# S5 skip term added in PSUM instead of on VectorE, and the constants' ring slot given back by TensorE

## The chip, the core and the metric

The program runs on one core of one Trainium2 chip. The metric is the device time of one execution in microseconds (us), and for a kernel it is the median of its runs. Engines are named as in the profile: PE is TensorE's matrix multiply, PEld its weight load, DVE is VectorE, ACT is ScalarE, POOL is GpSimd, SP is SyncE, which here issues most of the DMAs (SPq in the rows).

## What is computed

The reference is two layers of a backbone: adaLN-modulated norm, a token mixer, and a product-key retrieval over experts. The mixer has two branches; the change is in the first, an S5 diagonal state-space layer with 32 groups of 16 channels and 64 complex states a group:

```python
def _s5(u, uc, B_re, B_im, C_re, C_im, d_skip, ...):
    d = d_skip.astype(f32).reshape(SSM_GROUPS, SSM_GROUP)
    def drive(tg):
        return jnp.einsum('blgi,gpi->blgp', tg.astype(jnp.complex64), b_in)
    def readout(h, tg):
        y = jnp.einsum('blgp,gip->blgi', h, c_out).real + d * tg
        return y.reshape(y.shape[0], y.shape[1], SSM_WIDTH)
    ...
    h_f = _s5_scan(bu, *fwd, hc_f[:, -1])
    h_b = flip(_s5_scan(flip(bu), *bwd, hc_b[:, 0]))
    y = readout(h_f + h_b, ug)
```

The term `d * tg` is the skip: every channel's input times its own factor is added to the output.

## The kernel before

**The S5 part.** The kernel cuts the sequence of 512 tokens (256 context, 256 latent) into 64 chunks of 8 tokens. Inside a chunk the state-space layer is a short convolution: 15 matrices of 16x16 per group, one for each distance from -7 to 7, called taps. Between chunks the states go through a scan. The skip is the diagonal matrix diag(d) added to the tap of distance 0. In each layer the 32 groups are done in four rounds of 8 groups (`S5_ITER`, index `i`; `n = 4 * l + i`), and the steps of a round are functions that each engine's program calls in an order written out by hand. All waits are semaphores.

**A round, step by step.** SP loads the round's constants (`s5_bc`, 512 KB: eight 128-column blocks, B and C with their real and imaginary parts) into a slot of the ring. The ring has four slots; `load` waits until the slot's `used` count says that its last reader is done. DVE multiplies the constants with powers of the eigenvalues: `kernel_in` (tile `qk`) and `kernel_out` (tile `gk`). PE transposes `qk` (`weights`, line 940), ACT copies it to `wk`, and PE's `drive` makes the chunk inputs; DVE's `states` scans them and writes `hx`. PE's `taps` multiplies the constants in the ring slot with `gk` into PSUM bank 6: per half `g2`, for each of the three position blocks (112, 16 and 112 columns wide), a real and an imaginary product for each of four groups `j`. The four groups write four different 32-partition strips. The block of 16 columns at position 7 is distance 0. ACT's `taps_out` copies bank 6 to the tile `kbar`; DVE's `skip` adds the diagonal into `kbar` (two instructions, one for each half). SP's `taps` writes `kbar` to DRAM (`k_scratch`) and reads it back eight times, shifted, as the Toeplitz tile `mk`. PE's `read` then adds three products: `mk` with the chunk inputs, and `gk` with `hx` twice. ACT applies GELU, and `columns` transposes back.

**Who gives the ring slot back.** The skip's first instruction increments `used` for the constants' slot, its second increments `kbar_ready`, on which SP's `taps` waits:

```python
dve.wait_ge(k_copied, n + 1)
...
last.then_inc((used[(u + 4 * i) % RING], kbar_ready)[g2], 1)
```

**Order of the steps.** Beside the S5 rounds, PE does the side projections (`side(0..2, i)`, twelve in a layer, with weights that also come through the ring). In layer 0 these are three times as much work on PE (every fp32 operand split in a high and a low part), and DVE makes the low parts (`side_low`, line 1885, tile `elo`) and ACT the high parts (`side_high`, line 1413, tiles `wX` and `wA`). PE's order in a round is, in layer 0: drive, side 0, read, chunks of the next round, side 1, weights, columns, weights, side 2, taps of the next round; in layer 1: drive, side 0, side 1, read, chunks, columns, weights, taps of the next round, weights, side 2. DVE's order in layer 1 is, from the second round on: `kernel_in(i + 1)`, `states(i)`, `phases(i + 1)`, `kernel_out(i + 1)`, `skip(i + 1)`. SP's order is: load of the constants of round i + 1, then `taps(i)`, then the next side weights; so `k_scratch` is issued right behind the load of the next constants.

Of the kernel before, what the change touches and what calls it, by code (L numbers as in the profile page):

```python
# [22 lines left out]
P = 128  # L23
DM = 1024
KD = DM // P
# [216 lines left out]
def build_program(nc, a, until=None):  # L242
    stages = STAGES if until is None else STAGES[:until]
    ctx = ExitStack()
    with ctx:
# [3 lines left out]
        def sem(name):  # L249
# [28 lines left out]
        mcst = sb("mcst", [P, M_N], on=mix)  # L278
        cond0 = sb("cond0", [P, KD, 32], on=mix)
        mcol = sb("mcol", [P, 48], on=mix)  # L280
# [179 lines left out]
        q_ready, g_ready, w_ps, w_copied = sem("q_ready"), sem("g_ready"), sem("w_ps"), sem("w_copied")  # L460
        k_ps, k_copied, kbar_ready, k_out, m_in = (
            sem("k_ps"), sem("k_copied"), sem("kbar_ready"), sem("k_out"), sem("m_in"))
        u2_ps, u2_copied, s_ps, s_taken, hx_ready = (
# [118 lines left out]
        def _(sp):  # L582
# [66 lines left out]
            for st in stages:  # L649
# [13 lines left out]
                elif kind == "s5":  # L663
                    def taps(i):

                        n = 4 * l + i
                        sp.wait_ge(kbar_ready, n + 1)
                        scratch = a["k_scratch"][n]
                        sp.dma_start(scratch, kbar[:, :, :]).then_inc(k_out, 16)
                        sp.wait_ge(k_out, 16 * (n + 1))  # L670
                        for b in range(T8):
                            src = scratch.rearrange("(j r) g x -> r g j x", j=4)[0:16, :, :, 16 * b:16 * b + P]
                            dst = mk[16 * b:16 * b + 16, :, :].rearrange("p (g j) x -> p g j x", g=2)
                            sp.dma_start(dst, src).then_inc(m_in, 16)
# [124 lines left out]
        def _(pe):  # L799
# [39 lines left out]
            for st in stages:  # L839
# [75 lines left out]
                elif kind == "s5":  # L915
# [27 lines left out]
                    def taps(i):  # L943

                        n, v = 4 * l + i, u + 4 * i
                        pe.wait_ge(g_ready, n + 1)
                        pe.wait_ge(yn_ready, n)
                        for g2 in range(2):
                            for pos, at, w, kern in ((0, 16, 112, B_BRE), (7, 128, 16, B_RE), (8, 0, 112, B_FRE)):
                                for c in range(2):  # L950
                                    for j in range(4):
                                        g = 4 * g2 + j
                                        b_ = ring[:, v % RING, (kern + c) * P + 16 * g:(kern + c) * P + 16 * g + 32]
                                        o = g2 * 256 + 16 * pos
                                        last = mm(ps[32 * j:32 * j + 32, 6, o:o + w], b_, gk[:, c, g, at:at + w],
                                                  c == 0, c == 1)
                        last.then_inc(k_ps, 1)

# [401 lines left out]
        def _(act):  # L1360
# [76 lines left out]
            for st in stages:  # L1437
# [68 lines left out]
                elif kind == "s5":  # L1506
# [22 lines left out]
                    def taps_out(i):  # L1529

                        n = 4 * l + i
                        act.wait_ge(k_ps, n + 1)
                        act.wait_ge(k_out, 16 * n)
# [299 lines left out]
        def _(dve):  # L1833
# [59 lines left out]
            for st in stages:  # L1893
# [106 lines left out]
                elif kind == "s5":  # L2000
# [65 lines left out]

                    def skip(i):

                        n = 4 * l + i
                        dve.wait_ge(k_copied, n + 1)  # L2070
                        for g2 in range(2):
                            d = par[:, N_D + 2 * n + g2:N_D + 2 * n + g2 + 1]
                            k0 = kbar[:, g2, 112:128]
                            last = v.scalar_tensor_tensor(k0, cst[:, C_DIAG:C_DIAG + 16], d, k0, ALU.mult, ALU.add)
                            last.then_inc((used[(u + 4 * i) % RING], kbar_ready)[g2], 1)

# [38 lines left out]
                    kernel_in(0)  # L2115
                    kernel_out(0)
                    if not l:
                        side_low(0)
                    skip(0)
                    for i in range(S5_ITER):  # L2120
# [12 lines left out]
                        if ahead:  # L2133
                            kernel_out(i + 1)
                            if not l:
                                side_low(3 * i + 3)
                            skip(i + 1)
                elif kind == "ret":
# [472 lines left out]
```

## Time and profile before

| | us |
|---|---|
| median of 3 runs (lowest to highest) | 3045.65 (3042.7 to 3051.29) |
| the profiled execution | 3050.62 |
| its span, first to last instruction | 3048.8 |
| of it, S5 and retention of layer 0, window 142 to 380 | 238 |
| of it, S5 of layer 1, window 1971 to 2138 | 167 |
| PE busy in the span | 2809.0 (92%) |
| DVE busy | 2353.7 (77%) |
| ACT busy | 1400.0 (46%) |

The profile is of one execution. Its page gives the busy time of each engine; the chain of waits follows the work that ended last back from the end, and what does not lie on it costs nothing. The experts stage is one piece of the chain, 1063.46 us of PE matmuls in layer 0 and 632.40 us in layer 1; the change touches neither. A timeline row gives start, duration and, in brackets, the idle time before it with what ended it. TensorE's granted clock is 1.00 at 2.4 GHz and 0.50 at 1.2 GHz. An fp32 matmul stands in the trace as two matmul instructions.

### The profile page before, as it was taken

How to read it: one execution, taken by the hardware profiler on the slowest of the kernel's cores; microseconds unless marked ns; L12 is line 12 of the kernel's file. 1: busy time of each engine (PE TensorE's matmuls, PEld its weight loads, DVE VectorE, ACT ScalarE, POOL GpSimd, SP SyncE). 2: the span in 40 equal slices, each digit the busy share in tenths (PEclk: the TensorE clock that was granted, in tenths of full speed). 3: DMA queues.
4: the chain of work that ended last, by engine and by line, in shares of the span. 5: the costliest groups of instructions: out<-in, count | busy, mean ns of one | idle time of the engine just before them, and what ended most of it. 6: DMA issues, size and time to landing. Idle time of an engine off the chain costs nothing.

```text
span 3048.8 us, 51549 instructions
## 1 busy us (share of the span) xinstructions
PE 2809.0 (92%) x18001; PEld 2468.0 (81%) x18001; DVE 2353.7 (77%) x4588; ACT 1400.0 (46%) x2214; POOL 317.4 (10%) x384
## 2 busy tenths in 40 slices
PE   6999999768899999999999998979874999999998
PEld 5778877547899999999999997868863888888887
DVE  5488555899977777777777776686679999888887
ACT  4343531218744444444444444322524766666664
POOL 0000000006311111111111110000003200000010
PEclk9999999779999999999999999989986999999999
DMA  6522232653478787887777774233340488888886
GB/s 242 205 89 91 91 106 100 276 209 126 151 254 298 252 290 257 289 287 262 252 250 253 254 256 151 89 95 118 124 146 28 170 319 313 317 317 314 322 307 223
DMA packets 164629, 647.32 MB, mean 212 GB/s; under 512 B 15632, under 2 KB 49584, under 8 KB 125232
## 3 DMA queue, kind: packets, MB, share of 16 engines
q1 hardware_dynamic: 135520, 434.15, 41.2%
q0 software_dynamic: 29008, 211.86, 18.8%
q8 instruction: 59, 0.97, 0.1%
q14 instruction: 42, 0.34, 0.0%
HBM read 626.12 MB, written 19.79 MB: 212 GB/s over the span
## 4 chain that ended last, share of the span: by engine, by line
PE 78%; DVE 17%; DMA 2%; ACT 2%; issue 1%; SPq 0%; DVEq 0%; ACTq 0%
PE ps L803 77%; DVE hot L2391 3%; DVE hot L2386 1%; DVE hot L2389 1%; DMA ring<-in_w_mod 1%; DVE loP L1945 1%; DVE topi L2281 1%; DVE topi L2289 1%; DVE sc L2283 1%; DVE top L2286 0%; DVE top L2278 0%; PE ps L940 0%; DVE gst L2099 0%; DVE elo L1879 0%; DVE rs L1845 0%
## 5 line engine op out<-in xcount | busy, mean ns | idle before, releaser
L803 PE MATMUL ps<-h2a,ehi 128*128 128x384 f32 x2048 | 521.7, 335 | 1.4 <-DVE elo L2401 1.4
L1807 ACT ACTIVATE ehi<-ring 128x1024 fp32r<-128x1024 f32 x256 | 271.5, 1060 | 360.5 <-PE ps L803 360.1
L2436 DVE TENSOR_TENSOR elo<-ring,ehi 128x1024 fp32r<-128x1024 f32 x256 | 313.2, 1223 | 106.7 <-ACT ehi L1807 106.6
L803 PEld LDWEIGHTS ps<-h2a,ehi 128*128 128x128 f32 x2048 | 373.1, 188 | 11.7 <-DVE elo L2401 1.9
L803 PE MATMUL ps<-h2b,ehi 128*128 128x192 f32 x2048 | 346.6, 272 | 1.8 <-DVE elo L2401 1.8
L742 POOL DMA_INDIRECT gbuf<-in_expert_rows,gidx x192 | 181.7, 946 | 1583.7 <-DVE yg L2424 1466.9
L803 PE MATMUL ps<-h2a,elo 128*128 128x384 f32 x1024 | 343.7, 336 | 0.0
L803 PEld LDWEIGHTS ps<-h2b,ehi 128*128 128x128 f32 x2048 | 320.0, 191 | 13.2 <-DVE elo L2401 2.1
L2401 DVE TENSOR_TENSOR elo<-ring,ehi 128x1024 fp32r<-128x1024 f32 x256 | 312.0, 1219 | 8.4 <-ACT ehi L1780 8.4
L803 PE MATMUL ps<-h2b,elo 128*128 128x192 f32 x1024 | 280.9, 274 | 0.0
L1780 ACT ACTIVATE ehi<-ring 128x1024 fp32r<-128x1024 f32 x256 | 269.0, 1052 | 6.7 <-DMA ring<-in_experts 6.7
L2424 DVE SCALAR_TENSOR_TENSOR yg<-gbuf,gw,yg 128x1024 f32<-128x1024 f32 x192 | 245.8, 1280 | 25.0 <-ACT gw L1801 25.0
L803 PE MATMUL ps<-ehi,wB 128*128 128x512 f32 x768 | 241.2, 395 | 0.3 <-DVE wB L2456 0.3
L803 PE MATMUL ps<-ehi,whA 128*128 128x512 f32 x768 | 238.7, 391 | 0.0
L803 PE MATMUL ps<-ehi,wlA 128*128 128x512 f32 x768 | 238.0, 391 | 0.0
L803 PE MATMUL ps<-elo,whA 128*128 128x512 f32 x768 | 237.9, 391 | 0.0
L2414 DVE SCALAR_TENSOR_TENSOR gbuf<-gbuf,h2n 128x1024 f32<-128x1024 f32 x192 | 234.1, 1219 | 0.0
L803 PEld LDWEIGHTS ps<-h2b,elo 128*128 128x128 f32 x1024 | 196.5, 192 | 0.0
L803 PEld LDWEIGHTS ps<-h2a,elo 128*128 128x128 f32 x1024 | 192.2, 188 | 0.0
L1817 ACT ACTIVATE actA<-ps 128x384 f32<-128x384 f32 x128 | 63.0, 492 | 275.6 <-PE ps L803 275.6
L803 PE MATMUL ps<-hot 128*128 128x128 f32 x1152 | 155.1, 287 | 32.2 <-ACT hot L1767 26.0
L803 PEld LDWEIGHTS ps<-hot 128*128 128x128 f32 x1152 | 141.6, 195 | 46.1 <-issue 43.9
(401 smaller groups left out, 5375.9 us busy)
## 6 DMA issues: line engine op xcount, KB each, us to landing
ring<-in_experts SPq DMA_DIRECT2D x512, 512.0 KB, 5.2
ring<-in_w_mod SPq DMA_DIRECT2D x48, 1024.0 KB, 7.7
ring<-in_w_side SPq DMA_DIRECT2D x24, 1024.0 KB, 5.0
ring<-in_w_front SPq DMA_DIRECT2D x12, 1024.0 KB, 6.4
ring<-in_w_merge SPq DMA_DIRECT2D x16, 768.0 KB, 4.2
ring<-in_w_q SPq DMA_DIRECT2D x12, 1024.0 KB, 5.0
gate_scratch<-spill SPq DMA_DIRECT2D x48, 256.0 KB, 2.0
gateA<-gate_scratch SPq DMA_DIRECT2D x4, 3072.0 KB, 20.9
```

Of the source, the lines that this page charges most:

```text
L742: pool.indirect_dma_start(gbuf[:, k % 2, :], None, a[f"expert_rows{l}"], bass.IndirectOffsetOnAxis(gidx[:, at:at + 1], 0)).then_inc(gather ...
L803: return pe.matmul(out, w, x, start=start, stop=stop, **k)
L1780: act.activation(ehi[:, k % 2, :], ring[:, (u + k) % RING, 0:DM], ACT.Copy).then_inc(uhi_ready, 1)
L1807: act.activation(ehi[:, 2 + k % 2, :], ring[:, (u + k) % RING, DM:2 * DM], ACT.Copy).then_inc(vhi_ready, 1)
L1817: act.activation(actT[:, k % 2, :], ps[:, 6 + k % 2, 0:dense_tokens(l)], ACT.Gelu).then_inc(act_ready, 1)
L1945: last = v.scalar_tensor_tensor(by_four(loP[:, k, :], s_), by_four_of(scaled(l, k, s_)), modT[:, l, 0, k, side:side + 1], by_four(hiP[:, k ...
L2281: v.max_index(i_[:, 0:8], t_[:, 0:8], a_)
L2391: v.tensor_tensor(hot[:, g, 0, :, :], row.unsqueeze(1).to_broadcast([P, 4, P]), idxT[:, 0, 4 * n:4 * n + 4].unsqueeze(2).to_broadcast([P, ...
L2401: v.tensor_tensor(elo[:, r, 0:DM], ring[:, r, 0:DM], ehi[:, k % 2, :].bitcast(F32), ALU.subtract).then_inc(ulo_ready, 1)
L2414: v.scalar_tensor_tensor(rows, rows, 1.0, h2n[:, :], ALU.mult, ALU.mult, accum_out=ga[:, at]).then_inc(dot_ready, 1)
L2424: v.scalar_tensor_tensor(yg[:, :], gbuf[:, n % 2, DM:2 * DM], gw[:, at], yg[:, :], ALU.mult, ALU.add).then_inc(acc_done, 1)
L2436: v.tensor_tensor(elo[:, r, DM:2 * DM], ring[:, r, DM:2 * DM], ehi[:, 2 + b, :].bitcast(F32), ALU.subtract).then_inc(vlo_ready, 1)
```

## The change

The diagonal is made once in a layer for all rounds: DVE writes `dsk` (128x256: for each round and half of both layers a 128x16 block, the diagonal pattern `cst[:, C_DIAG...]` times the channel's factor in `par`), between `kernel_out(0)` and the first `side_low`. It stands in the memory of `cond0`, whose last reader is PE's work before `mod_col`. PE's `taps` waits for it (`d_ready`) and, behind the real and imaginary products of the 16-column block, adds a third product for each of the four groups: the identity's 32 columns with `dsk`, eight matmuls a round. The last product of `taps` increments `used` for the constants' slot, ACT's `taps_out` waits on that count in place of `k_ps`, and SP's `taps` waits on ACT's copy (`k_copied`). DVE's `skip` is gone.

```diff
-        cond0 = sb("cond0", [P, KD, 32], on=mix)
+        lend = ExitStack()
+        cond0 = sb("cond0", [P, KD, 32], on=lend)
+        lend.close()
+        dsk = sb("dsk", [P, 2 * DEPTH * S5_ITER, 16], on=mix)
...
                     def taps(i):
...
-                        sp.wait_ge(kbar_ready, n + 1)
+                        sp.wait_ge(k_copied, n + 1)
...
                         pe.wait_ge(g_ready, n + 1)
+                        pe.wait_ge(d_ready, l + 1)
                         pe.wait_ge(yn_ready, n)
...
-                                                  c == 0, c == 1)
-                        last.then_inc(k_ps, 1)
+                                                  c == 0, c == 1 and pos != 7)
+                                if pos == 7:
+                                    for j in range(4):
+                                        o = g2 * 256 + 16 * pos
+                                        mm(ps[32 * j:32 * j + 32, 6, o:o + 16], ident[:, 32 * j:32 * j + 32],
+                                           dsk[:, 2 * n + g2, :], False, True)
+                        last.then_inc(used[v % RING], 1)
...
                     def taps_out(i):
...
-                        act.wait_ge(k_ps, n + 1)
+                        unit_used(act, u + 4 * i)
...
-                    def skip(i):
-
-                        n = 4 * l + i
-                        dve.wait_ge(k_copied, n + 1)
-                        for g2 in range(2):
-                            d = par[:, N_D + 2 * n + g2:N_D + 2 * n + g2 + 1]
-                            k0 = kbar[:, g2, 112:128]
-                            last = v.scalar_tensor_tensor(k0, cst[:, C_DIAG:C_DIAG + 16], d, k0, ALU.mult, ALU.add)
-                            last.then_inc((used[(u + 4 * i) % RING], kbar_ready)[g2], 1)
+                    def skips():
+
+                        dve.wait_ge(mod_col, 2)
+                        v.tensor_tensor(dsk[:, :, :], cst[:, C_DIAG:C_DIAG + 16].unsqueeze(1).to_broadcast([P, 16, 16]),
+                                        par[:, N_D:N_D + 16].unsqueeze(2).to_broadcast([P, 16, 16]), ALU.mult).then_inc(d_ready, 1)
...
                     kernel_out(0)
+                    skips()
                     if not l:
                         side_low(0)
-                    skip(0)
...
-                            skip(i + 1)
```

The first place is DVE at the start of layer 0's S5 stage, behind `kernel_out(0)`, in the kernel before:

```order
L2059 TENSOR_TENSOR gk<-gk,scr 128x8x16 [waits dve_own]
L2060 SCALAR_TENSOR_TENSOR gk<-gk,scr 128x8x16
L1885 TENSOR_TENSOR elo<-ring,wX 128x2048 [waits swh_ready,g_ready]
L2074 SCALAR_TENSOR_TENSOR kbar<-cst,par,kbar 128x16 [waits k_copied]
L2074 SCALAR_TENSOR_TENSOR kbar<-cst,par,kbar 128x16
L2081 MEMSET scr 128x8
L2082 COPY scr<-r 128x8x63
L2085 MEMSET gst 128x16 [waits s_ps,table_ready]
```

and in the changed kernel:

```order
L2067 TENSOR_TENSOR gk<-gk,scr 128x8x16 [waits dve_own]
L2068 SCALAR_TENSOR_TENSOR gk<-gk,scr 128x8x16
L2078 TENSOR_TENSOR dsk<-cst,par 128x256 [waits mod_col,g_ready]
L1893 TENSOR_TENSOR elo<-ring,wX 128x2048 [waits swh_ready]
L2085 MEMSET scr 128x8
L2086 COPY scr<-r 128x8x63
L2089 MEMSET gst 128x16 [waits s_ps,table_ready]
```

The two `kbar` instructions went away, and `dsk` came in ahead of `elo`, directly behind the instruction that sets `g_ready`.

The second place is PE at the same point, `taps(0)` of layer 0 between the two `weights` (L940); before:

```order
L940 MATMUL ps<-cst,qk 128x128 x7
L803 MATMUL ps<-gk,ring 32x112 [waits yn_ready,g_ready,mod_out]
L803 MATMUL ps<-gk,ring 32x112 x7
L803 MATMUL ps<-gk,ring 32x16 x8
L803 MATMUL ps<-gk,ring 32x112 x16
L803 MATMUL ps<-gk,ring 32x16 x8
L803 MATMUL ps<-gk,ring 32x112 x8
L940 MATMUL ps<-cst,qk 128x128 [waits w_copied,q_ready]
```

and in the changed kernel:

```order
L942 MATMUL ps<-cst,qk 128x128 x7
L805 MATMUL ps<-gk,ring 32x112 [waits d_ready,yn_ready,g_ready,mod_out]
L805 MATMUL ps<-gk,ring 32x112 x7
L805 MATMUL ps<-gk,ring 32x16 x8
L805 MATMUL ps<-dsk,cst 32x16 x4
L805 MATMUL ps<-gk,ring 32x112 x16
L805 MATMUL ps<-gk,ring 32x16 x8
L805 MATMUL ps<-dsk,cst 32x16 x4
L805 MATMUL ps<-gk,ring 32x112 x8
L942 MATMUL ps<-cst,qk 128x128 [waits w_copied,q_ready]
```

Two rows of four products came in behind the narrow ones, and the first product waits for `d_ready` too. All eight rounds change in this way.

The third place is DVE in layer 1 between `kernel_out(2)` and `kernel_in(3)`; before:

```order
L2060 SCALAR_TENSOR_TENSOR gk<-gk,scr 128x8x16
L2074 SCALAR_TENSOR_TENSOR kbar<-cst,par,kbar 128x16 [waits k_copied,g_ready]
L2074 SCALAR_TENSOR_TENSOR kbar<-cst,par,kbar 128x16
L2035 TENSOR_TENSOR qk<-ring,pw 128x1024 [waits w_ps,unit_in1]
L2036 TENSOR_TENSOR scr<-ring,pw 128x1024
```

and in the changed kernel:

```order
L2067 TENSOR_TENSOR gk<-gk,scr 128x8x16 [waits dve_own]
L2068 SCALAR_TENSOR_TENSOR gk<-gk,scr 128x8x16
L2043 TENSOR_TENSOR qk<-ring,pw 128x1024 [waits w_ps,unit_in1,g_ready]
L2044 TENSOR_TENSOR scr<-ring,pw 128x1024
L2045 TENSOR_TENSOR qk<-ring,pw 128x1024
```

The wait for ACT's copy of the taps is gone from DVE; what is left there is the wait for the constants in the ring (`unit_in1`).

## Rows read from the trace of the kernel before

**Rows 1.** The page: the chain of waits, shares of the span by engine.
```profile
PE 78%; DVE 17%; DMA 2%; ACT 2%; issue 1%; SPq 0%; DVEq 0%; ACTq 0%
```

**Rows 2.** Chain of waits, layer 0, first round: start, duration.
```profile
147.28 2.80 PE ps L803 x87
...
151.94 1.03 ACT wk L1526
...
157.89 0.10 DVE gst L2090
```

**Rows 3.** Timeline, same stretch: DVE, weight load and ACT before the scan.
```profile
146.90 0.28 DVE L2060 SCALAR_TENSOR_TENSOR gk<-gk,scr 128x128 f32<-128x128 f32 x1
147.26 2.29 DVE L1885 TENSOR_TENSOR elo<-ring,wX 128x2048 fp32r<-128x2048 f32 x1
147.25 2.43 PEld L803 LDWEIGHTS ps<-gk,ring 128*32 128x32 f32 x96 [3.36 <-issue]
157.22 0.61 ACT L1519 ACTIVATE tab<-phase 128x512 f32<-128x512 f32 x1
2172.16 0.43 DVE L2242 TENSOR_TENSOR mt<-mt,pj 128x256 f32<-128x256 f32 x1
```

**Rows 4.** Windows on PE: busy, instructions present, clock; two pairs, then all engines.
```profile
246.15:246.16 0.01, 0.01 (x12) 1.00 0.00 0
246.15:246.27 0.12, 0.12 (x26) 1.00 0.00 0
2013.83:2013.84 0.01, 0.01 (x8) 0.50 0.00 0
2013.83:2014.00 0.17, 0.17 (x20) 0.50 0.00 0
148.20:150.10 1.90, 1.90 (x57) 1.57 (x49) 1.35 (x1) 0.00 (x0) 0.00 (x0) 0.52 0.00 0
```

**Rows 5.** Chain of waits, layer 0, second round.
```profile
203.01 0.47 ACT kbar L1535
203.51 0.25 DVE kbar L2074
...
204.14 5.26 DMA k_scratch<-kbar
```

**Rows 6.** Timeline, layer 0: last part of `states`, first of `read`.
```profile
215.05 0.69 DVE L2110 TENSOR_TENSOR hx<-scr 64x512 f32<-64x512 f32 x1
216.43 0.44 PE L803 MATMUL ps<-mk,u 128*64 128x128 f32 x4 [1.04 <-DMA mk<-k_scratch]
261.52 0.44 PE L803 MATMUL ps<-mk,u 128*64 128x128 f32 x4 [0.49 <-DVE hx L2110]
```

**Rows 7.** Timeline of PE, layer 1: taps of two rounds, matmuls behind two reads.
```profile
1974.99 1.99 PE L803 MATMUL ps<-gk,ring 128*32 128x112 f32 x96
2013.03 3.64 PE L803 MATMUL ps<-gk,ring 128*32 128x112 f32 x96 [7.10 <-DVE gk L2060]
2044.27 1.11 PE L803 MATMUL ps<-cst,pj 128*64 128x64 f32 x32
2083.16 1.13 PE L803 MATMUL ps<-cst,pj 128*64 128x64 f32 x32
```

**Rows 8.** Chain of waits, layer 1, from the third round's taps on.
```profile
2044.49 1.23 DVE gk L2055
...
2053.03 3.59 PE ps L803 x96
...
2057.59 3.86 DMA ring<-in_s_bc
```

**Rows 9.** Timeline of DVE, layer 1: end of `kernel_out(0)`, start of `kernel_out(3)`.
```profile
1973.70 0.28 DVE L2060 SCALAR_TENSOR_TENSOR gk<-gk,scr 128x128 f32<-128x128 f32 x1
2084.13 1.22 DVE L2055 TENSOR_TENSOR gk<-ring,pw 128x1024 f32<-128x1024 f32 x1
```

**Rows 10.** Timeline of PE, clock low: matmuls that take the whole array, one behind another.
```profile
150.02 1.88 PE L940 MATMUL ps<-cst,qk 128*128 128x128 f32 x8
```

More of the change, by code:

```diff
@@ L460, in build_program @@
         q_ready, g_ready, w_ps, w_copied = sem("q_ready"), sem("g_ready"), sem("w_ps"), sem("w_copied")
-        k_ps, k_copied, kbar_ready, k_out, m_in = (
-            sem("k_ps"), sem("k_copied"), sem("kbar_ready"), sem("k_out"), sem("m_in"))
+        d_ready, k_copied, k_out, m_in = sem("d_ready"), sem("k_copied"), sem("k_out"), sem("m_in")
         u2_ps, u2_copied, s_ps, s_taken, hx_ready = (
```

## The prediction

> **What bounds the kernel now.** I read the page's chain of waits first: 78% of the span is PE, 17% DVE, 2% DMA, 2% ACT [rows 1]. The two expert stages are 1,696 us of that chain and the change leaves them alone. It can act only in the two S5 stages, 238 and 167 us long, so I went through the chain there round by round, and then asked the timelines which of several nearly simultaneous events ends each wait. The removed `skip` is on the chain at two of eight rounds only.
>
> In layer 0 the first round is led by `taps(0)`: PE waits for `gk`, then taps, `weights`, ACT's copy to `wk`, one conversion and the tables on ACT, and only then DVE's scan [rows 2]. ACT's last table ends at 157.83, the scan starts at 157.89 [rows 2, 3]. In the second round the chain goes through the skip: ACT's `kbar` copy ends at 203.48, the skip's first instruction starts at 203.51, `k_scratch` is issued at 204.14, lands 5.26 us later, and PE's `read` starts at 216.43 after 1.04 us idle, ended by `mk` [rows 5, 6]. In rounds three and four `read` waits 0.49 us for `hx` instead; one of the two rows is shown [rows 6]. In layer 1 rounds two and four begin behind DVE work, and in the third the chain runs taps, `kbar`, skip, load of the constants, `kernel_in` [rows 8].
>
> **The new products (x).** Each round gets eight matmuls, 16 instructions in the trace, between products of the same shape: 128 rows, 32 columns, 16 wide. What does one such instruction add? The windows count the instructions that are present: between 246.16 and 246.27 fourteen more come in, 7.9 ns each, at the high clock; between 2013.84 and 2014.00 twelve more, 13.3 ns each, at the low one [rows 4]. The four strips evidently run side by side, since each instruction lasts far longer than that. So x is 16 x 7.9 = 0.13 us at 2.4 GHz and 16 x 13.3 = 0.21 us at 1.2 GHz. The low end is nothing, if they fill time that PE spends on finishing the wide ones. The high end is the mean over all taps, 1.99 / 96 = 21 ns and 3.64 / 96 = 38 ns [rows 7], which is 0.33 and 0.61 us; those means are mostly wide products, so I take the windows' value.
>
> The rounds' clocks: the first taps of layer 0 take 2.80 us, between the two levels, with the clock down to 0.52 from 148.2 on [rows 2, 4]; I give them 0.20. The next three, and the first of layer 1 (1.99 us), run at the high clock: 4 x 0.13 = 0.52. The last three of layer 1 run at the low one (3.64 us in the row shown, 3.59 and 3.64 in the two others) [rows 7, 8]: 3 x 0.21 = 0.63. PE's taps precede the next `drive` in every round, in the first rounds through `weights` and ACT, so all of it lies on the path: 0.20 + 0.52 + 0.63 = **+1.35 us**. (In layer 1, `read` and `kernel_out` follow PE without a gap; in layer 0, `read` follows `hx`, and `hx` follows `drive`.)
>
> The Trainium skill speaks against exactly such products: "TensorEngine Tiling (Array Packing)", Instruction Overhead, says that each matmul has some 60 cycles of overhead, so that a very narrow one lasts as long as one of 60. The narrow instructions of this trace come in every 7.9 ns, less than 60 cycles of the high clock, 25 ns, so the rule as a spacing isn't borne out here. By the rule, as an estimate, x would be 0.40 and 0.80 us.
>
> **Making `dsk` (d).** In layer 0 it goes ahead of `elo`, right behind the `gk` instruction that releases the taps. That instruction ends at 147.18, PE's weight load starts at 147.25 and `elo` at 147.26 [rows 3]. `dsk` starts where `elo` did; no row has its operands, but one of the same size and engine, 128x256 fp32, takes 0.43 [rows 3]. So it ends at 147.69 and PE starts 0.07 later, at 147.76, half a microsecond later: **+0.50 us**, with nothing to cover it, as PE's queue is empty there. What is late next: taps, `wk`, ACT's tables, scan, `read`, all one chain. `elo` moves by under 0.4 us and has slack, since its reader comes after `drive`. In layer 1 `gk` is done at 1973.98 and PE is busy with `weights` until taps start at 1974.99 [rows 7, 9]; `dsk` is ready at about 1974.45. Nothing; without that cover it would cost the same 0.5.
>
> **What the shorter route gives back.** (a) The skip's own time, two instructions of 0.25 at eight rounds, is DVE time ahead of a scan that waits for `drive` anyway. Nothing, apart from the routes below.
>
> (b) Layer 0, second round. SP no longer waits for DVE, and the load of the next constants, which stands ahead of `k_scratch` on SP's queue, is already issued when PE ends its taps. `k_scratch` follows ACT's copy directly, at 203.53 instead of 204.14, so 0.61 us earlier [rows 5]; or more, since it no longer travels right behind a 512 KB load. ACT's copy there waits for a conversion, not for PE, so x doesn't delay it. But `read` needs `hx` as well: the last `hx` instruction ends at 215.74, and from such an end to `read` it takes 0.14 [rows 6]. So `read` can't start before 215.88: the gain is 216.43 - 215.88 = **-0.55 us**, and x, counted above, moves that bound. The other three rounds of the layer give nothing: there `hx` or the first round's tables come last.
>
> (c) Layer 1, third round. The constants' load is issued at 2057.59, although taps ended at 2056.62 [rows 8]; now it goes out at about 2056.64, 0.95 earlier. `kernel_in(3)`, `states(2)`, `phases(3)` and `kernel_out(3)` follow in one piece on DVE, so `kernel_out(3)` could start at 2083.18 instead of 2084.13 [rows 9]. It also waits for `read(2)`. PE's next matmul behind `read` starts at 2083.16; in the round before, that start was at 2044.27 and DVE went on at 2044.49, 0.22 later [rows 7, 8]. So PE holds it until 2083.38: **-0.75 us**. The second round has the same load wait on DVE, but its `kernel_out(2)` is led by PE already (the chain has `gk` at 2044.49 behind PE): nothing. The fourth round has no load to wait for.
>
> SP's own order doesn't change; its eight `mk` reads and the side weights behind them move forward with `k_scratch`, and no wait on the chain ends with them in these rounds.
>
> **Sum.** 0.50 + 1.35 - 0.55 - 0.75 = **+0.55 us**. Against the profiled execution (3050.62: span 3048.8 and 1.82 around it) that is 3051.2. That execution lies 4.97 above the median of the runs, and the difference carries over: 3045.65 + 0.55 = **3046.2 us**. The measurement of this kernel tells about 0.3%, 9.1 us, from no change; the forecast is within it.
>
> **The rivals.**
> - *The narrow products keep the mean spacing* (0.33 and 0.61; mixed 0.47): x sums to 0.47 + 1.32 + 1.83 = 3.62, the total to +2.8, 3048.5. For it: PE has to switch its moving tile from `gk` to `dsk`. Against: rows 4. The chance is 0.07. The rule cited above would make it about +4, in the same direction.
> - *The clock.* PE's idle time ahead of the first taps grows by 0.50 us, and the clock is seen to fall within these taps. If all of them run low, they take 3.64 instead of 2.80, and the `weights` behind them stay low; if something like that also happens at layer 1's waits, 0.8 to 1.6 us at each of two or three places: +2 to +5, 3048 to 3051. Chance 0.08.
> - *Slower by more than 0.3%: the new products don't run side by side.* All four read one `dsk` block, where the four of before read four blocks of `gk`. Alone and at the low clock, a full-array matmul takes 1.88 / 8 = 0.24 us [rows 10]. Eight of them are 1.9 us a round, 15 us in all, less 1.3 given back, plus 0.5: 3060. It decides from (9.1 + 0.8) / 64 = 0.155 us a product on. For it: no row shows four strips sharing a moving tile. Against: their outputs lie in different strips exactly as before. Chance 0.03.
> - *Faster: the second round's whole idle time and the load's whole lead are won* (1.04 and 0.95), x is hidden, and `dsk` costs 0.5: -1.5, 3044.2. For it: both waits end with what the change moves. Against: `hx` and `read(2)` follow at once. Chance 0.06. It too would look like no change.
> - *The change doesn't shorten anything*, as another transfer takes the place of the earlier load: +1.85, 3047.5. Chance 0.06.
>
> That leaves 0.70 for the forecast, whose own terms put it between -0.8 (x = 0) and +2.8.
>
> **Numbers.** Every case but one lies within 9.1 us of before, so "same" holds nearly all; I leave 0.03 more for slower and 0.04 for faster, for the spread of the medians and for what I didn't see. The range is mostly the spread of the runs (2.95 below and 5.64 above their median) around sums from -1.5 to +5: 3041 to 3052.
>
> **What the changed profile would show.** The weight load of layer 0's first taps about 0.5 us after `gk` ends, with `dsk` between, 0.43 long. 112 instructions in each taps group instead of 96, longer by 0.1 to 0.2 us. `read` of layer 0's second round led by `hx`, not by `mk`, PE's idle time there near 0.5 us. In layer 1 the load of the constants issued within 0.1 us of the end of the taps, DVE waiting for it from the end of `gk` on, and `kernel_out(3)` led by PE. The prediction is wrong if taps grow by more than a microsecond, if `read` in that round still waits for `mk`, or if the low clock lasts visibly longer in either S5 stage.

## The result and the profile after

The changed kernel takes 3052.69 us (median of 10 runs, 3048.83 to 3057.3) against 3048.7 for the kernel before in 10 runs beside it (3042.7 to 3052.45): a ratio of 1.0018 with an interval of 1.0010 to 1.0026, or 3 to 8 us more. (The ratio is the one on record; the two medians alone differ by 3.99.) The forecast was +0.55 us, at 3046.2. That number was built on a median of 3045.65 from three runs; ten runs of the same kernel give 3048.7. So 3.05 of the 6.5 us by which the forecast's time is too low are the base, and 3.4 are what the change cost beyond the forecast.

The page of the changed kernel: span, PE's row, the chain by engine.

```profile
span 3055.1 us, 51790 instructions
PE 2814.3 (92%) x18129; PEld 2472.5 (81%) x18129; DVE 2351.5 (77%) x4574; ACT 1401.2 (46%) x2214; POOL 318.6 (10%) x384
PE 77%; DVE 18%; DMA 2%; ACT 2%; issue 1%; SPq 0%; DVEq 0%; ACTq 0%
```

PE has 128 matmuls more than before (18,001), the 16 a round that were announced. The shares of [rows 1] hardly move, so I read the places of the prediction one by one.

**Layer 0, first round.** Timeline of DVE and PE:

```profile
146.62 0.28 DVE L2068 SCALAR_TENSOR_TENSOR gk<-gk,scr 128x128 f32<-128x128 f32 x1
146.94 0.42 DVE L2078 TENSOR_TENSOR dsk<-cst,par 128x256 f32<-128x256 f32 x1
...
147.62 1.15 PE L805 MATMUL ps<-gk,ring 128*32 128x112 f32 x30 [3.17 <-DVE dsk L2078]
...
151.26 1.09 PE L942 MATMUL ps<-cst,qk 128*128 128x128 f32 x8
```

`gk` ends at 146.90 and PE starts 0.72 later, led by `dsk`; before, it started 0.10 after the end at 147.18 [rows 2, 3]. So d is 0.62.

**Layer 0, second round**, timeline of PE at `taps(1)`, `drive` and `read(1)`:

```profile
199.26 0.70 PE L805 MATMUL ps<-gk,ring 128*32 128x112 f32 x32
...
201.37 2.09 PE L805 MATMUL ps<-u,wk 128*64 128x64 f32 x64
...
215.24 0.44 PE L805 MATMUL ps<-mk,u 128*64 128x128 f32 x4 [0.49 <-DVE hx L2114]
```

`read` is led by `hx` and no longer by `mk`, with 0.49 us idle instead of 1.04 [rows 6]. The taps take 2.11 from their start to `drive`, where the round before the change took 1.92.

**Layer 1, first round.** Here is what I had not foreseen. Timeline of PE from `weights` on, then two windows (busy time of PE, weight load, DVE, ACT and POOL, then the granted clock, the DMA share and GB/s):

```profile
1975.23 1.09 PE L942 MATMUL ps<-cst,qk 128*128 128x128 f32 x8
1976.25 0.70 PE L805 MATMUL ps<-gk,ring 128*32 128x112 f32 x32
...
1977.85 0.39 PE L805 MATMUL ps<-gk,ring 128*32 128x112 f32 x6
1980.11 0.40 PE L805 MATMUL ps<-gk,ring 128*32 128x112 f32 x8 [1.87 <-issue]
1980.44 1.86 PE L942 MATMUL ps<-cst,qk 128*128 128x128 f32 x8
1983.41 3.68 PE L805 MATMUL ps<-u,wk 128*64 128x64 f32 x64 [1.11 <-ACT wk L1534]
1987.02 3.26 PE L805 MATMUL ps<-pj,ring 128*128 128x256 f32 x13
```

```profile
1978.00:1980.00 2.00, 0.24 (x10) 0.01 (x1) 0.00 (x0) 0.00 (x0) 0.00 (x0) 1.00 0.00 0
1983.00:1987.00 4.00, 3.58 (x64) 3.49 (x64) 0.00 (x0) 3.41 (x5) 0.00 (x0) 0.50 0.41 140
```

PE stands still for 1.87 us in the middle of the taps, eight matmuls before their end. "issue" says that nothing in the profile released it: no semaphore, no engine. Behind the stall the clock is at 0.50, so `weights` takes 1.86 instead of 1.09, and `drive` 3.68; in the kernel before, `drive` took 2.08 there, at 2.4 GHz. From the start of the taps to the end of `drive` it is 10.77 us (1976.25 to 1987.02) against 6.14 before: 0.19 for the new products, 1.87 of stall, 0.21 more for the last eight matmuls, 0.76 for `weights` and its wait, 1.60 for `drive`.

**Layer 1, third round**, chain and DVE's timeline:

```profile
2058.05 3.85 PE ps L805 x112
2061.91 1.34 PE ps L942 x8
```

```profile
2089.00 1.22 DVE L2063 TENSOR_TENSOR gk<-ring,pw 128x1024 f32<-128x1024 f32 x1 [0.23 <-PE ps L805]
```

`kernel_out(3)` is led by PE, 0.22 behind its matmul at 2088.78, as forecast. The taps at the low clock took 3.85 against 3.64 for the like round [rows 7].

To compare kernels I use one stretch below, **layer 1's stage**: from the start of ACT's first `wk` copy of the layer to the start of its last `dtmp` (L1582). ACT's timeline of the changed kernel has both ends:

```profile
1976.38 1.03 ACT L1534 ACTIVATE wk<-ps 128x1024 f32<-128x1024 f32 x1
2142.37 0.71 ACT L1582 ACTIVATE dtmp<-ring,lg 128x512 f32<-128x512 f32 x1
```

That is 165.99 us; before, it was 161.62 (1975.12 to 2136.74). So 4.4 of the 6.3 us between the two spans are in it.

Why should PE stand still with nothing to wait for? The DMA view of a half microsecond shortly ahead of the stall (1977.5 to 1978.0) has an unusual packet:

```profile
## 3 DMA queue, kind: packets, MB, share of 16 engines
q8 instruction: 1, 0.02, 12.0%
q1 hardware_dynamic: 2, 0.00, 0.2%
```

It is one packet of instructions, 16 KB, which starts at 1977.7, and the row of SP shows a 1 MB load, issued 4.6 us ahead of the packet and 5.1 long to its landing by the DMA view:

```profile
1973.07 0.33 SPq L597 DMA_DIRECT2D ring<-in_w_side  x1
```

In the trace the load's packets run from 1974.02 to 1977.71, and the packet of instructions starts at 1977.70, as the last of them ends.

The Trainium skill, "Runtime: NRT & Kernel Launch", Instruction fetch mechanics, says that each engine's instructions come in 16 KiB blocks, 256 instructions, through a DMA queue of the sequencer's own, while it executes the block it has, and that the cost of crossing a block's end is mostly hidden. A block's size agrees with the experiments below; that it is hidden does not hold at this place. The theory: the change moves PE's block boundary into these taps, and the block comes late because of the load ahead of it.

### The profile page after: what moved, and what is told of

Its sections match the earlier page's. It is cut to its first block, busy times and chain, and to the rows that moved or that the text cites. A ratio compares the mean times of both kernels' runs of the same rounds, so it can differ in the third digit from the quotient of the medians.

```text
span 3055.1 us, 51790 instructions
## 1 busy us (share of the span) xinstructions
PE 2814.3 (92%) x18129; PEld 2472.5 (81%) x18129; DVE 2351.5 (77%) x4574; ACT 1401.2 (46%) x2214; POOL 318.6 (10%) x384
## 4 chain that ended last, share of the span: by engine, by line
PE 77%; DVE 18%; DMA 2%; ACT 2%; issue 1%; SPq 0%; DVEq 0%; ACTq 0%
PE ps L805 76%; DVE hot L2394 3%; DVE hot L2389 1%; DVE hot L2392 1%; DMA ring<-in_w_mod 1%; DVE loP L1953 1%; DVE topi L2284 1%; DVE topi L2292 1%; DVE sc L2286 1%; DVE gst L2103 0%; DVE top L2289 0%; DVE top L2281 0%; DVE elo L1887 0%; DVE rs L1853 0%; PE ps L942 0%
```

## The experiments

Ratios are to the kernel before, run on the same chip, with 95% intervals; where there is none, the kernel was only profiled. The stages are from one profile each. "To taps(3)" is the first part of the stage, from its start to the start of the fourth round's taps. "Packet" is the start of the instruction packet nearest to the start of the stage, relative to that start. In the kernel before, after_align, give_back and before_late (+1.1 to +1.2) the packet ahead of it came about 17.5 us before the stage, so the nearest one isn't the block that these taps need; in the others the one ahead of it came 28 to 30 us before.

| kernel | median (us) | ratio | stage of layer 1 | to taps(3) | stall in first taps | packet |
|---|---|---|---|---|---|---|
| before | 3048.7 | | 161.62 | 117.55 | none | +1.1 |
| after | 3052.69 | 1.0018 [1.0010, 1.0026] | 165.99 | 121.16 | 1.87 | +1.3 |
| after_again | 3050.08 | 1.0009 [1.0000, 1.0018] | 164.20 | 120.72 | 1.86 | +1.5 |
| before_shift | 3063.12 | 1.0047 [1.0034, 1.0061] | 162.59 | 118.05 | none | +1.4 |
| after_align | 3061.19 | 1.0036 [1.0023, 1.0049] | 161.38 | 117.80 | none | +1.1 |
| give_back | 3046.7 | 0.9994 [0.9983, 1.0004] | 160.51 | 117.02 | none | +1.1 |
| after_late | 3048.23 | 1.0003 [0.9995, 1.0012] | 161.20 | 117.80 | none | -1.3 |
| before_late | 3048.38 | 1.0000 [0.9992, 1.0009] | 160.81 | 117.56 | none | +1.2 |
| dsk_last_late | 3050.66 | 1.0008 [0.9999, 1.0016] | 161.11 | 117.53 | none | -0.6 |
| before_shift150 | 3071.82 | | 164.79 | 121.45 | 1.81 | +1.5 |
| shift150_again | 3066.43 | | 164.43 | 120.92 | 1.80 | +1.4 |
| shift150_late | 3062.25 | | 162.94 | 118.31 | none | -1.1 |

The first part tells the kernels with the stall (120.72 to 121.45) clearly from those without it (117.02 to 118.31). What follows in the stage depends on the clock of that execution. The matmuls of `weights` in the fourth round, PE's timeline of the two profiles of the changed kernel:

```profile
2101.32 1.97 PE L942 MATMUL ps<-cst,qk 128*128 128x128 f32 x8
```

```profile
2093.55 1.09 PE L942 MATMUL ps<-cst,qk 128*128 128x128 f32 x8
```

Around these taps the granted clock is 0.50 over 6.8 us in the first profile (windows) and 0.75 on average over as long a stretch in the second, and from `taps(3)` to the fourth `drive` it takes 12.75 and 11.40 us. The kernel before, before_shift and shift150_late have a slow fourth round too (11.99, 12.47, 12.54), the eight others take 11.17 to 11.51. So differences of about 1.5 us between two whole stages can be this alone.

**after_again: the changed kernel once more**, without an edit.

> The changed kernel once more. Its first trace has one PE stall inside layer 1's first taps (1.87 us, put down to issue, eight matmuls before the group's end), with a 16 KB packet of the instruction queue just ahead of it, and the clock at 1.2 GHz for 6.8 us behind it; the stage's offset to the kernel before grows there from 1.3 to 6.1 us. Theory A (code loading): the stall depends on where the instruction stream stands, so it is at the same matmul again, 1.5 to 2.3 us long, and the kernel is 3 to 6 us slower than before. Theory B (chance, or a slower stage elsewhere, as the route stage of layer 0, whose offset grew by 3.6 us in that one trace): the stall is gone or elsewhere, and the offset comes from another stage.

PE's timeline has the stall again, at the same instruction:

```profile
1973.08 0.40 PE L805 MATMUL ps<-gk,ring 128*32 128x112 f32 x8 [1.86 <-issue]
1976.28 3.69 PE L805 MATMUL ps<-u,wk 128*64 128x64 f32 x64 [1.11 <-ACT wk L1534]
```

So it belongs to the program. The ratio's interval means 0 to 5 us more than before, so the total alone doesn't bear out the 3 to 6 us of theory A. The stage is 2.6 us longer than before, although this execution's span (3044.7) is shorter than that of the kernel before: the spans scatter by more than the effect, and only stages can be compared from single profiles.

**before_shift: the kernel before, with 130 more instructions on PE** ahead of layer 1 (260 waits for a count long reached; the trace has 51,679 instructions against 51,549). Of the change it has nothing but about the shift.

```diff
                 elif kind == "norm1" and l:
+                    for _ in range(260):
+                        pe.wait_ge(const_in, 48)
                     norm_mean(st, sq1, TL)
```

> The kernel before, nothing of the change in it, but 130 instructions longer on PE ahead of layer 1's norm: 260 waits for a semaphore that is long there, two in an instruction, in a gap of 6.3 us in which PE waits anyway. That is the shift that the change's products bring (128 instructions and two waits in layer 0). Theory A: a stall of 1.5 to 2.3 us put down to issue appears on PE near the first taps or the drive of layer 1, the clock may fall behind it, and the kernel is 2 to 5 us slower than before. Theory B (the products, dsk and the wait cost it): no stall, time within 1 us of before, plus what of the padding shows in the gap (under 1 us).

No stall, and a stage of 162.59: 130 instructions of shift alone don't do it. The 13 us in the total, where under 1 was expected, are the price of the added instructions themselves, told of at the end. The packet comes as late as in the changed kernel (+1.4); why nothing stops on it is told with shift150_again.

**after_align: the changed kernel with 126 more**, which with the change's own 128 instructions in layer 0 and its waits makes about one block of 256 ahead of layer 1's taps. 252 waits are added, at the place where before_shift has its 260.

```diff
+                    for _ in range(252):
+                        pe.wait_ge(const_in, 48)
```

> The changed kernel with 126 such instructions at the same place, so that from there on it stands 256 instructions (16 KB) behind the kernel before, as if the packets were cut where they were. Theory A: no stall in layer 1's first taps, its stage there takes what the prediction's terms give (within 1 us of the 166 us of before), the kernel is 3 to 5 us faster than the changed one and within 1.5 us of before. Theory B: the stall or the time stays, 3 to 6 us above before.

The packets return to the places that they had before (17.5 us ahead of the stage and 1.1 behind its start; in the changed kernel 28.5 ahead and 1.3 behind), and the stall is gone with all new products in place: `weights` follows the taps directly and the stage is 161.38. The products alone are not at fault. The total, 11 us above before, holds the price of the added instructions and tests nothing.

**give_back: the kernel before with the change's second half alone.** The taps' last product gives the slot back; the skip stays on DVE.

```diff
-                        last.then_inc(k_ps, 1)
+                        last.then_inc(used[v % RING], 1)
...
-                        act.wait_ge(k_ps, n + 1)
+                        unit_used(act, u + 4 * i)
...
-                            last.then_inc((used[(u + 4 * i) % RING], kbar_ready)[g2], 1)
+                        last.then_inc(kbar_ready, 1)
```

> One half of the change alone: the last product of the taps gives the constants' slot back and ACT waits on that, but the skip stays on DVE and SP waits for it; no new matmul, no dsk, the same number of PE instructions. By the prediction's terms it saves 0.55 us at read of layer 0's second round (PE's idle time there falls from 1.04 to about 0.5, ended by hx) and 0.75 us in layer 1's third round, so 1.3 us in all, 3044 to 3048 by the median of before. If the route through the slot is worth nothing, both waits stand as before. Theory A says that no stall is in layer 1's first taps.

Timeline of PE, `read` of layer 0's second round:

```profile
212.37 0.44 PE L803 MATMUL ps<-mk,u 128*64 128x128 f32 x4 [0.48 <-DVE hx L2110]
```

`read` is led by `hx` here too. So the skip on DVE doesn't stand in the way of (b) in this profile. That the earlier load brings it is not shown: `mk` arrives late by a margin that varies from one execution to the next. In the five other profiles in which the skip gives the slot back and `mk` comes last, PE waits 1.04 to 1.62 us there; in shift150_late, which has neither half of the change, it waits 0.49 for `hx`. The stage is 1.1 us shorter than before (0.5 to `taps(3)`), within the scatter; the median is the lowest of all, but the ratio's interval includes no change.

**after_late: the changed kernel with the 1 MB load elsewhere.** In layer 1 the third side weights are loaded behind the store of the first taps. PE's instructions stay as they are.

```diff
-                    for k in range(3):
+                    for k in range(2 if l else 3):
                         load(u + 1 + k, a["w_side"][l, k])
                     load(u + 4, a["s5_bc"][l, 1])
                     taps(0)
+                    if l:
+                        load(u + 3, a["w_side"][l, 2])
```

> The changed kernel, but SP issues the third side load of layer 1 (1 MB, needed some 40 us later) behind the first round's taps instead of ahead of the constants. PE's instructions are the same. Both traces of the changed kernel have the packet of instructions start some 2.9 us after the place in the stream where the others do, while this load occupies the 16 DMA engines, and PE stands still for 1.87 us until it is in. Theory A1 (the packet waits behind the load): the packet starts at least 1.5 us earlier against the first taps, the stall is gone or under 0.3 us, the clock stays at 2.4 GHz through the first drive, the S5 stage of layer 1 is 2.5 to 4.5 us shorter than in the changed kernel and the whole within 1.5 us of before. Theory A2 (only the place in the stream decides): the stall stays at the same matmul and the time as well.

PE's timeline at the same taps, and the instruction packet, in window 1974 to 1976:

```profile
1976.16 0.70 PE L807 MATMUL ps<-gk,ring 128*32 128x112 f32 x32
...
1977.76 0.58 PE L807 MATMUL ps<-gk,ring 128*32 128x112 f32 x14
1978.27 1.09 PE L944 MATMUL ps<-cst,qk 128*128 128x128 f32 x8
1980.47 2.08 PE L807 MATMUL ps<-u,wk 128*64 128x64 f32 x64 [1.11 <-ACT wk L1536]
```

```profile
q8 instruction: 1, 0.02, 4.2%
```

The last fourteen matmuls run on without a break, `weights` and `drive` keep the high clock, and the packet starts at 1975.0, 1.3 us ahead of the stage's start instead of 1.3 behind. The stage loses 3.0 to 4.8 us against the two profiles with the stall, its first part 2.9 to 3.4. The ratio is 1.0003; its interval overlaps with after_again's, so the totals by themselves don't show the gain.

PE's timeline has a short stop elsewhere, in layer 0's second round:

```profile
201.59 1.38 PE L807 MATMUL ps<-u,wk 128*64 128x64 f32 x39
203.42 0.97 PE L807 MATMUL ps<-u,wk 128*64 128x64 f32 x25 [0.45 <-issue]
```

after_align has it at the same matmul, 0.32 us. In these two profiles the instruction packet has ended 2.55 and 2.43 us behind the start of that round's taps, in the three others of a kernel with the change after 1.89 to 1.94, without a stop. So a block that is late stops PE there too, with no 1 MB load beside it.

**before_late: the same reorder in the kernel before**, as a control.

> The control: the same reordering of one load in the kernel before. It has no stall there, so theory A1 and A2 both say no change, within 1 us of before. If the load's place is worth something by itself, it is seen here.

Its ratio is 1.0000 and its stage 160.81, 0.8 less than before; to `taps(3)` it takes 117.56, as before (117.55), and the 0.8 is the fourth round's clock. So the reorder is worth nothing visible by itself; after_late's gain is the stall and what follows from it. In layer 0 its `read` still waits for `mk` (PE's timeline), as in [rows 6]:

```profile
211.81 0.44 PE L805 MATMUL ps<-mk,u 128*64 128x128 f32 x4 [1.41 <-DMA mk<-k_scratch]
```

**dsk_last_late: after_late with the wide products of both halves first**, then the wait for `d_ready`, then the narrow ones and `dsk`.

```diff
-                        pe.wait_ge(d_ready, l + 1)
...
-                        for g2 in range(2):
-                            for pos, at, w, kern in ((0, 16, 112, B_BRE), (7, 128, 16, B_RE), (8, 0, 112, B_FRE)):
+                        blocks_ = ((0, 16, 112, B_BRE), (8, 0, 112, B_FRE)), ((7, 128, 16, B_RE),)
+                        for half_, g2 in ((0, 0), (0, 1), (1, 0), (1, 1)):
+                            if (half_, g2) == (1, 0):
+                                pe.wait_ge(d_ready, l + 1)
+                            for pos, at, w, kern in blocks_[half_]:
```

> The load moved as in after_late, and the taps put in another order: the wide products of both halves first, then the wait for dsk, then the narrow ones with dsk's as the last. By the prediction's term d, PE starts layer 0's first taps 0.5 to 0.6 us earlier against the end of gk (0.07 behind it instead of about 0.7), with x as it was. So the whole is 0.5 us under after_late and about 0.5 us under before, which only the profile can show.

Timelines of DVE and PE in layer 0:

```profile
145.11 0.28 DVE L2072 SCALAR_TENSOR_TENSOR gk<-gk,scr 128x128 f32<-128x128 f32 x1
145.43 0.42 DVE L2082 TENSOR_TENSOR dsk<-cst,par 128x256 f32<-128x256 f32 x1
145.49 2.30 PE L807 MATMUL ps<-gk,ring 128*32 128x112 f32 x77 [2.82 <-issue]
```

PE starts 0.10 after `gk` ends, beside `dsk`: the 0.62 of d is taken away there. The total doesn't show it (1.0008 against after_late's 1.0003, the intervals overlap): 0.6 us is below what the runs tell.

**before_shift150: the kernel before with 150 more instructions on PE.** It has nothing of the change.

```diff
+                    for _ in range(300):
+                        pe.wait_ge(const_in, 48)
```

> The kernel before, 150 instructions longer on PE ahead of layer 1's norm (in before_shift 130 of them cost 13.6 us at that place, so expect 15 to 16 us there). In before_shift the end of the 16 KB block fell, counted from the changed kernel's stall, between the second weights and drive, where PE waits for ACT anyway. Theory A1 and A2: 20 instructions more move it back into the transposes or the last matmuls of the first taps, and a stall of 1 to 2.3 us appears there, in a kernel that has nothing of the change; the stage is 2 to 4 us longer than in before_shift. If the stall belongs to the new products: none.

**shift150_again: the same kernel once more.**

> The kernel before with 150 pairs' worth of satisfied waits, once more. If the stall belongs to the place in the stream together with the load, it returns: 1.7 to 1.9 us without work inside layer 1's first taps, behind a packet of the instruction queue, and an S5 stage of 164 to 165.5 us. If it was chance of that one execution, no stall over 0.5 us and 161 to 162.5 us.

Both show the stall, 1.81 and 1.80 us. PE's timeline of the second:

```profile
1988.09 1.99 PE L803 MATMUL ps<-gk,ring 128*32 128x112 f32 x94
1991.87 0.35 PE L803 MATMUL ps<-gk,ring 128*32 128x112 f32 x2 [1.80 <-issue]
1992.15 1.09 PE L942 MATMUL ps<-cst,qk 128*128 128x128 f32 x8
1994.36 2.08 PE L803 MATMUL ps<-u,wk 128*64 128x64 f32 x64 [1.11 <-ACT wk L1528]
```

The places agree by count, with two instructions for each matmul (as many weight loads as matmuls stand on the page). In the changed kernel PE stops behind 104 matmuls of these taps, 88 of them old: 176 old instructions, and 160 new ones ahead of them (128 in layer 0, 32 here), 336 together, or 338 with the change's two waits for `d_ready`. Here it stops behind 94, or 188, with 150 ahead: 338. By the same sum before_shift has its boundary 338 - 130 = 208 instructions, 104 matmuls, behind the start of the taps: just where `weights` ends and PE waits 1.11 us for `wk` anyway. That would be why the stall doesn't show there.

The clock falls behind the stall in both profiles of the changed kernel and in before_shift150 (`drive` 3.68 to 3.69), but not in shift150_again: its `weights` takes 1.09 and its `drive` 2.08, both at 2.4 GHz.

**shift150_late: before_shift150 with the load moved** as in after_late.

> This is the kernel before with 150 pairs' worth of satisfied waits on PE ahead of layer 1's norm, as in the kernel whose profile showed PE standing still for 1.81 us in layer 1's first taps and an S5 stage of 164.81 us, and with the load of layer 1's third side weights moved behind the store of the first taps. The instructions on PE stand at the same places as there. Theory A1, the instruction packet arrives late because the 1 MB load runs beside it: PE doesn't stand still over 0.5 us in these taps, and the S5 stage of layer 1 falls to 161 +- 1 us. Rival A2, the place in PE's instruction stream alone does it: a stall of 1.8 to 1.9 us in the same taps and 164 to 165 us.

```profile
1984.05 1.99 PE L805 MATMUL ps<-gk,ring 128*32 128x112 f32 x96
1985.97 1.09 PE L944 MATMUL ps<-cst,qk 128*128 128x128 f32 x8
```

The stall is gone, with PE's instructions where they were, and the packet starts 1.1 us ahead of the stage's start instead of 1.4 behind. The stage is 162.94, outside the 161 +- 1 expected and 1.7 above after_late's. Of this, 1.2 lie between `taps(3)` and the fourth `drive` (12.54 against 11.32), where the clock stays low longer, and 0.5 ahead of them; before_shift, at 162.59, is like it. To `taps(3)` it is 2.6 to 3.1 us less than with the stall. Theory A2, the place alone, is refuted, as the stall is gone.

## Why the prediction was wrong

**The step that failed is the sum's completeness.** "Sum. 0.50 + 1.35 - 0.55 - 0.75 = +0.55 us" prices what the added instructions execute and has no term for what they displace. They also shift PE's stream by 130 or so instructions from layer 1 on, and with it the point at which PE needs its next block of instructions. By the count above, the lead is the time that PE takes over the block in hand, 128 matmuls with their weight loads. In the changed kernel this block begins in the 32 `cst,pj` matmuls at 1974.15 to 1975.23 and ends at 1978.24, some 3.5 us later; after_late's packet starts in the middle of that stretch (1975.0), the changed kernel's only at 1977.7. In the kernel before, the block ends 82 instructions into the taps and PE doesn't stop there: counted back by 128 matmuls it begins among the side products at 1960.77 and lasts some 15 us, and the packet for the next one had come at 1957.57. That a packet is asked for as PE enters a block is my reading of these times, no row states it. The stop costs 1.87 us, and the low clock behind it 2.6 more (0.21 + 0.76 + 1.60). Layer 1's stage is longer by 4.4 us in one profile and by 2.6 in the other, its first part by 3.6 and 3.2, where the sum's terms gave 0.0 for that layer (0.13 + 0.63 - 0.75). The base of three runs, 3.05 us too low, did the rest of the miss and has nothing to do with the mechanism. shift150_again and shift150_late show place and load separately, in kernels without the change.

**The clock rival had the size, not the cause.** It gave +2 to +5 us and 3048 to 3051, with 0.08 of the chance, by idle time at "layer 1's waits". The low clock came, but behind a stop that is no wait at all. In layer 0 the clock's fall was moved rather than lengthened, by these two profiles: all of the first taps ran low (3.64 to the start of `weights`, 2.80 before [rows 2]), but `weights` then took 1.09 where it had taken 1.83. From PE's start to the `wk` copy it is 4.78 against 4.66, +0.12. The clock's place there changes from one execution to the next: in before_shift, whose layer 0 is the kernel before's, the same taps take 1.99 and ran high throughout. From these taps to the first `read` it is 20.62 there and 22.23 in the kernel before; in the changed layer 0 it is 20.80 (after_align, after_late) to 22.36. At the high clock the difference is 0.18, which is x.

**x** was right in kind. Strips run side by side and the narrow products come in far faster than the mean; the rivals with mean spacing and with 3060 us are both out. At 1.2 GHz the 0.21 is exact (3.85 against 3.64, both 112 against 96 matmuls in a round behind DVE's `gk`). At 2.4 GHz it is 0.19 (2.11 against 1.92) where I took 0.13 from the windows' spacing. Four rounds with 0.06 more: +1.6 instead of +1.35.

**d** was 0.62, not 0.50. The operation took 0.42 (0.43 forecast), but PE started 0.26 after its end, where I had carried over the 0.07 of the weight load behind `gk`. dsk_last_late removes it by order. In layer 1 `dsk` (1975.30 to 1975.72) is hidden behind `weights`, as forecast.

**(b)** held in the profile of the changed kernel: `read` follows `hx` by 0.14, and the round from taps to `read` is 15.98 (199.26 to 215.24) against 16.34 (200.09 to 216.43, [rows 6]). That is -0.36, and -0.55 by the bound if x's 0.19 is taken off. `hx` leads in all five profiles of a kernel with the change. In after_late and after_align the round is 16.68 and 16.55 all the same, as `hx` comes later by the short stop in `drive`. Which part of the change it comes from is not shown.

**(c)** held in mechanism: PE leads, 0.22 behind. From the taps' start to `kernel_out(3)` it is 30.95 (2058.05 to 2089.00) against 31.10 (2053.03 to 2084.13, [rows 8, 9]), a gain of 0.15, not 0.54 net of x. PE, which holds the step, had grown by 0.60 itself (taps and then a `weights` that still ran at the low clock, 1.34). I had let PE's path behind the taps keep its length. Even the 0.15 is not resolved: the same stretch takes 31.01 to 31.75 in the six other profiles without the new products and 30.95 to 31.67 in the five with them.

Where the stall is absent, the runs agree with the forecast, but can't confirm it: after_late against before_late, the same order of loads in both, is 1.0003 to 1.0000, or +0.9 us with an uncertainty of some 4; their stages in layer 1 differ by +0.4.

Layer 1's stage is 1.8 us shorter in the second profile of the changed kernel, with the same stall; 1.35 of it is the fourth round's clock. What stays open: why the clock fell behind the stall in three profiles of four; and in the first profile 1.9 of the 6.3 us between the spans lie outside the stage, while the second profile's span (3044.7) has nothing of them. So the stall and its cause are shown by the stages, and that they make up the whole 3 to 8 us of the total is argued. In all five profiles with the load and a shifted stream (the four with the stall, and before_shift) the packet starts within 0.02 us of the end of the load's last packet; what makes it wait for that is not shown. Not tried: a run in which the load alone is made smaller.

## What to carry to other kernels

Instructions added to an engine that runs short instructions can cost more than their own time: they move its block boundaries, and all code behind them. Where PE is idle by "issue" in the middle of a group, look for a 16 KB instruction packet and for a large load that ends as it starts. If the stop is there, move that load by a step, and test by adding instructions that do nothing: a stop that comes and goes with their number isn't the work's fault. Price it as the stall plus the time that the clock stays low behind it; in the four profiles here that was from nothing to 2.6 us, behind a stall of 1.8 to 1.9.

## What the runs showed of the hardware

- **A block of PE's instructions is 256 long.** Shifted by some 256 (after_align) the packets return to their places; shifted by 130 (before_shift) they come where the changed kernel's do. A load of 1 MB ahead of the packet, whose last packet ended as it started, put its start off by 2.5 to 2.6 us in two pairs of kernels (+1.3 to -1.3; +1.4 to -1.1). PE went on 2.4 us after the packet's start (1977.7 to 1980.11), and 2.1 to 2.3 us after it in the three other profiles with the stall.
- **Waits for counts long reached aren't free on PE.** PE's timeline of before_shift, at the place of the added instructions:

```profile
1886.31 4.56 PE L803 MATMUL ps<-sq,cst 128*128 128x512 f32 x5 [11.25 <-issue]
```

At this place the kernel before has no idle time on PE (its wait of 6.4 us comes behind these matmuls), so the idle time is the price: 11.25 us for 130 of them, 13.26 to 14.04 for 150 in three profiles, 10.30 for the 126 of after_align, 82 to 94 ns each. A padding of that kind tests a place in the stream, but its own price has to be kept out of the comparison.
